# Expert weights streamed in 2 MB items through a ring of six slots instead of 1 MB items through twelve

### What is the reference?

```python
D_MODEL = 2048; SEQ = 256; N_EXPERTS = 16; EXPERT_FF = 1024; CAPACITY_FACTOR = 2
...
def expert_choice_ffn(h, w_router, w_gate, w_up, w_down):
    b, n, d = h.shape
    cap = CAPACITY_FACTOR * n // N_EXPERTS
    logits = jnp.einsum('bnd,de->ben', h, w_router).astype(jnp.float32)
    affinity = jax.nn.softmax(logits, axis=1)
    gates, idx = lax.top_k(affinity, cap)
    xe = jax.vmap(lambda hb, ib: hb[ib])(h, idx)
    hid = jax.nn.silu(jnp.einsum('becd,edf->becf', xe, w_gate)) * jnp.einsum('becd,edf->becf', xe, w_up)
    ye = jnp.einsum('becf,efd->becd', hid, w_down) * gates[..., None].astype(h.dtype)
    ...
```

### What was edited?

Items are 2 MB. Six slots are pairs of the old ones. A gate or up item is 512 rows, four neighbouring rows (16384 contiguous bytes) per partition, four items per matrix instead of eight; a down item is 512 rows of a half of the columns, in rows of 4096 bytes as before. The order of the model dimension on the partitions follows (`ffn_dims` with a stride of 4; `hid_dims` is added and not called), so router weights, norm weights and modulation columns are laid out with k=4. The matmuls are the same in number and shape. A slot is released, and refilled, when all of its 2 MB have been used. The first two of the four combine steps of an expert come after the third down item.

```diff
@@ -53,7 +53,12 @@
 
 def ffn_dims(k):
 
-    return slice(256 * (k // 2) + k % 2, 256 * (k // 2) + 256, 2)
+    return slice(512 * (k // 4) + k % 4, 512 * (k // 4) + 512, 4)
+
+
+def hid_dims(f):
+
+    return slice(256 * (f // 2) + f % 2, 256 * (f // 2) + 256, 2)
 
 
 def is_direct(b):
@@ -366,17 +371,21 @@
                     eng.wait_ge(kq_act, n_qq[b] + m - n_kq[b] + 1)
 
 
-    moe_slots = [4, 5, 6, 7] + sorted(range(4), key=lambda i: free_at[i]) + [8, 9, 10, 11]
+    moe_slots = [4, 6] + sorted((0, 2), key=lambda i: max(free_at[i], free_at[i + 1])) + [8, 10]
     RING = len(moe_slots)
+    ITEMS = 2 * RING
 
     m5_bank = (6, 7, 2, 6)
 
     def slot_buf(s):
         return ring[:, s, :] if s < 8 else (ring_b if s < 10 else ring_c)[:, s % 2, :]
 
-    wg_v = w_gate[0].rearrange("e (j p k) f -> e j p k f", p=P, k=2)
-    wu_v = w_up[0].rearrange("e (j p k) f -> e j p k f", p=P, k=2)
-    wd_v = w_down[0].rearrange("e (r k p) (j n) -> e j r p k n", p=P, k=2, n=1024)
+    def pair_buf(s):
+        return (ring[:, s:s + 2, :] if s < 8 else (ring_b if s < 10 else ring_c)[:, :, :]).rearrange("p a n -> p (a n)")
+
+    wg_v = w_gate[0].rearrange("e (j p k) f -> e j p k f", p=P, k=4)
+    wu_v = w_up[0].rearrange("e (j p k) f -> e j p k f", p=P, k=4)
+    wd_v = w_down[0].rearrange("e (r k p) (j n) -> e j r p k n", p=P, k=4, n=1024)
     win_v = w_in[0].rearrange("(k p) n -> p k n", p=P)
     wout_v = w_out[0].rearrange("(k p) n -> p k n", p=P)
     wmod_v = w_mod[0].rearrange("(k p) n -> p k n", p=P)
@@ -420,10 +429,10 @@
         def expert_item(e, i):
 
             s = moe_slots[i % RING]
-            what, j = i // 8, i % 8
-            dst = slot_buf(s).rearrange("p (k c) -> p k c", k=2)
+            what, j = i // 4, i % 4
+            dst = pair_buf(s).rearrange("p (k c) -> p k c", k=4)
             if what == 2:
-                src = wd_v[bass.ds(e, 1), j // 4, j % 4]
+                src = wd_v[bass.ds(e, 1), j // 2, j % 2]
             else:
                 src = (wg_v, wu_v)[what][bass.ds(e, 1), j]
             sp.dma_start(dst, src.rearrange("a p k f -> (a p) k f")).then_inc(ring_full[s], 16)
@@ -435,7 +444,7 @@
                 sp.wait_ge(ret_out, 8)
                 sp.wait_ge(ret_gated, 2)
             if s < 4:
-                _, b0, q0 = items[max(n for n in range(n_items) if slot[n] == s)]
+                _, b0, q0 = items[max(n for n in range(n_items) if slot[n] in (s, s + 1))]
                 sp.wait_ge(lo_split, CHUNKS * b0 + 4 * q0 + 4)
             if s == 8:
                 sp.wait_ge(chunk_used, CHUNKS * (NB + NO))
@@ -443,15 +452,15 @@
                 sp.wait_ge(r_pe, 1)
             expert_item(0, i)
         with sp.Fori(0, E - 1) as e:
-            for i in range(RING, RING + 24):
-
-                if i == 15:
-                    sp.wait_ge(moe_used, e * 24 + (i - RING + 2))
-                elif i != 16:
-                    sp.wait_ge(moe_used, e * 24 + (i - RING + 1))
-                expert_item(e + 1 if i >= 24 else e, i % 24)
-        for i in range(RING, 24):
-            sp.wait_ge(moe_used, 24 * (E - 1) + i - RING + 1)
+            for i in range(RING, RING + ITEMS):
+
+                if i == 7:
+                    sp.wait_ge(moe_used, e * ITEMS + (i - RING + 2))
+                elif i != 8:
+                    sp.wait_ge(moe_used, e * ITEMS + (i - RING + 1))
+                expert_item(e + 1 if i >= ITEMS else e, i % ITEMS)
+        for i in range(RING, ITEMS):
+            sp.wait_ge(moe_used, ITEMS * (E - 1) + i - RING + 1)
             expert_item(E - 1, i)
         for i, (t, half) in enumerate(((1, 0), (0, 0), (1, 1), (0, 1))):
             cs = slice(1024 * half, 1024 * half + 1024)
@@ -793,26 +802,29 @@
                 if ei:
                     pe.wait_ge(comb_add, g * 32 + (8 * ei + 1))
                 for m in range(2):
-                    for j in range(8):
+                    for j in range(4):
+                        i = 4 * m + j
+                        s = moe_slots[i % RING]
+                        w = pair_buf(s).rearrange("p (k c) -> p k c", k=4)
                         if ei == 0 and m == 0 and j == 0:
                             gather(g, 0)
                             gather(g, 1)
-                        if ei == 0 and m == 0:
-
-                            pe.wait_ge(xg_dve if j % 2 else xg_act, g * 4 + (j // 2 + 1))
-                        i = 8 * m + j
-                        s = moe_slots[i % RING]
-                        pe.wait_ge(ring_full[s], g * (16 * 8) + (fills[s] + 16 * (2 * ei + i // RING + 1)))
-                        w = slot_buf(s).rearrange("p (k c) -> p k c", k=2)
-                        for half in range(2):
-                            for kk in range(2):
-                                quad = 2 * ((j + half) % 2) + kk
-                                last = mm(bank[2 * m + half][32 * quad:32 * quad + 32, :],
-                                          xg[:, 2 * j + kk, CAP * ei:CAP * ei + CAP],
-                                          w[:, kk, 512 * half:512 * half + 512], start=j < 2, stop=j >= 6)
-                        last.then_inc(moe_used, 1)
-                        if ei == 0 and m == 0 and j < 6:
-                            gather(g, j + 2)
+                        for kp in range(2):
+                            if ei == 0 and m == 0:
+
+                                pe.wait_ge(xg_dve if kp else xg_act, g * 4 + (j + 1))
+                            if kp == 0:
+                                pe.wait_ge(ring_full[s], g * (16 * 8) + (fills[s] + 16 * (2 * ei + i // RING + 1)))
+                            for half in range(2):
+                                for kk in (2 * kp, 2 * kp + 1):
+                                    quad = (kk + 2 * half) % 4
+                                    last = mm(bank[2 * m + half][32 * quad:32 * quad + 32, :],
+                                              xg[:, 4 * j + kk, CAP * ei:CAP * ei + CAP],
+                                              w[:, kk, 512 * half:512 * half + 512], start=j == 0, stop=j == 3)
+                            if kp:
+                                last.then_inc(moe_used, 1)
+                            if ei == 0 and m == 0 and j < 3:
+                                gather(g, 2 * j + 2 + kp)
 
                 pe.wait_ge(g_ok, g * 4 + (ei + 1))
                 if ei == 0:
@@ -833,20 +845,20 @@
                 last.then_inc(summed, 1)
                 pe.wait_ge(hid_ok, g * 4 + (ei + 2))
                 pe.wait_ge(g_ok, g * 4 + (ei + 2))
-                for j in range(8):
-
-                    half, r = j // 4, j % 4
-                    s = moe_slots[(16 + j) % RING]
+                for j in range(4):
+
+                    half, r = j // 2, j % 2
+                    s = moe_slots[(8 + j) % RING]
                     pe.wait_ge(ring_full[s], g * (16 * 8) + (fills[s] + 16 * (2 * ei + 2)))
-                    w = slot_buf(s).rearrange("p (k c) -> p k c", k=2)
+                    w = pair_buf(s).rearrange("p (k c) -> p k c", k=4)
                     for n in range(2):
-                        for kk in range(2):
-                            quad = 2 * ((r + n) % 2) + kk
-                            last = mm(bank[2 * half + n][32 * quad:32 * quad + 32, :], hT[:, 2 * r + kk, :],
-                                      w[:, kk, 512 * n:512 * n + 512], start=r < 2, stop=r >= 2)
+                        for kk in range(4):
+                            last = mm(bank[2 * half + n][32 * kk:32 * kk + 32, :], hT[:, 4 * r + kk, :],
+                                      w[:, kk, 512 * n:512 * n + 512], start=r == 0, stop=r == 1)
                     last.then_inc(moe_used, 1)
-                    if j in (5, 6):
-                        combine(g, ei, j - 5)
+                    if j == 2:
+                        combine(g, ei, 0)
+                        combine(g, ei, 1)
                 combine(g, ei, 2)
                 combine(g, ei, 3)
 
@@ -870,8 +882,8 @@
         loads = [(small[:, 0:706], k_small), (nmc[:, :], nm), (nfc[:, :], nf),
                  (gnc[:, :], gn), (bcol[:, :, :], b_col), (dec[:, 0, :], dec_f.partition_broadcast(P)),
                  (dec[:, 1, :], dec_b.partition_broadcast(P)), (window[:, :], k_window),
-                 (wr[:, :, :].rearrange("p (j k) e -> p j (k e)", k=2),
-                  w_router[0].rearrange("(j p k) e -> p j (k e)", p=P, k=2))]
+                 (wr[:, :, :].rearrange("p (j k) e -> p j (k e)", k=4),
+                  w_router[0].rearrange("(j p k) e -> p j (k e)", p=P, k=4))]
         for dst, src in loads:
             act.dma_start(dst, src).then_inc(small_in, 16)
         for m in range(2):
@@ -1521,7 +1533,7 @@
             last.then_inc(og_ok, 1)
             for ei in range(4):
                 for m in range(2):
-                    dve.wait_ge(moe_used, g * 96 + (24 * ei + 8 * m + 8))
+                    dve.wait_ge(moe_used, g * 48 + (12 * ei + 4 * m + 4))
```

(6 more changed lines are left out.)

### Where does the old version spend its time?

How to read it: one execution, slowest core, us unless ns; L and a number is a source line. 1 busy time by engine, 2 the same in 40 slices (tenths; PEclk the granted TensorE clock), 3 DMA queues, 4 the chain that set the end, 5 groups by cost and what they waited for, 6 DMA issues and landing times.

```text
span 1773.8 us, 20240 instructions
## 1 busy us (share of the span) xinstructions
PE 1490.7 (84%) x7818; PEld 835.9 (47%) x7818; DVE 698.9 (39%) x1100; ACT 354.9 (20%) x622; POOL 99.5 (6%) x83
## 2 busy tenths in 40 slices
PE   2998999999999999989688788877787776888776
PEld 0557778877888777764133133211332121332212
DVE  1437776676767776652122022111211220222013
ACT  2433234233343345551000000000010000000001
POOL 0000000002331431000000000000000000000001
PEclk9999999999999999998877798678878887987686
DMA  9999657755647564588999999999999999999995
GB/s 340 386 357 294 218 202 251 279 180 201 239 164 262 202 248 166 182 323 310 419 418 415 416 420 416 416 417 420 415 415 418 418 416 416 419 418 415 417 420 228
DMA packets 155267, 593.24 MB, mean 334 GB/s; under 512 B 17838, under 2 KB 18214, under 8 KB 121390
## 3 DMA queue, kind: packets, MB, share of 16 engines
q1 hardware_dynamic: 144576, 580.95, 83.9%
q10 hardware_dynamic: 10606, 11.05, 2.0%
HBM read 589.80 MB, written 2.16 MB: 334 GB/s over the span
## 4 chain that ended last, share of the span: by engine, by line
PE 55%; DMA 32%; DVE 4%; SPq 3%; ACTq 2%; ACT 2%; issue 2%; POOL 0%; DVEq 0%; POOLq 0%
DMA ring<-in_w_up 13%; PE bank L529 8%; PE bank L531 7%; PE bank L530 7%; DMA ring_c<-in_w_up 7%; DMA ring_b<-in_w_down 6%; PE bank L845 5%; PE bank L780 4%; PE bank L810 4%; DMA ring<-in_w_gate 4%; SPq L429 3%; PE bank L831 3%; PE bank L525 2%; PE bank L527 2%; PE bank L526 2%; PE bank L771 2%
## 5 line engine op out<-in xcount | busy, mean ns | idle before, releaser
L810 PE MATMUL bank<-ring,xg 128*32 128x512 f32 x1536 | 237.0, 716 | 115.2 <-DMA ring<-in_w_up 55.2
L1236 DVE TENSOR_TENSOR whl<-ring,whl 128x512 fp32r<-128x512 f32 x280 | 213.5, 765 | 149.7 <-ACT whl L912 148.7
L912 ACT ACTIVATE whl<-ring 128x512 fp32r<-128x512 f32 x280 | 176.3, 630 | 303.7 <-PE bank L531 235.8
L529 PE MATMUL bank<-whl,uh 128*128 128x512 f32 x512 | 209.7, 410 | 4.9 <-DVE vv L1263 1.7
L531 PE MATMUL bank<-whl,ul 128*128 128x512 f32 x512 | 200.3, 391 | 0.0
L530 PE MATMUL bank<-whl,uh 128*128 128x512 f32 x512 | 200.2, 391 | 0.0
L1527 DVE COPY gup<-bank 128x512 f32<-128x512 f32 x32 | 22.1, 692 | 436.4 <-PE bank L810 436.4
L810 PEld LDWEIGHTS bank<-ring,xg 128*32 128x32 f32 x1536 | 36.4, 115 | 284.5 <-DMA ring<-in_w_up 137.0
L1219 DVE SCALAR_TENSOR_TENSOR part<-ring,csT,part 128x1024 f32<-128x1024 f32 x120 | 160.0, 1333 | 0.1
L1126 ACT ACTIVATE gup<-bank 128x512 f32<-128x512 f32 x32 | 18.7, 597 | 625.8 <-PE bank L810 625.8
L780 PE MATMUL bank<-yy,gcur 128*128 128x512 f32 x256 | 122.6, 611 | 14.2 <-DVE yy L1538 14.2
(11 more groups left out here) (224 smaller groups left out, 1481.1 us busy)
## 6 DMA issues: line engine op xcount, KB each, us to landing
ring<-in_w_gate SPq DMA_DIRECT2D x128, 1024.0 KB, 20.6
ring<-in_w_mod SPq DMA_DIRECT2D x96, 1024.0 KB, 7.2
ring<-in_w_up SPq DMA_DIRECT2D x64, 1024.0 KB, 23.8
ring<-in_w_down SPq DMA_DIRECT2D x64, 1024.0 KB, 24.0
ring<-in_w_in SPq DMA_DIRECT2D x54, 1024.0 KB, 5.3
ring_b<-in_w_up SPq DMA_DIRECT2D x32, 1024.0 KB, 26.7
ring_c<-in_w_up SPq DMA_DIRECT2D x32, 1024.0 KB, 26.0
ring_b<-in_w_down SPq DMA_DIRECT2D x32, 1024.0 KB, 19.1
```

Source lines behind the costliest of these rows:

```text
L529: mm(ps, hi[:, k, cols], wh, start=k == 0, stop=False)
L810: last = mm(bank[2 * m + half][32 * quad:32 * quad + 32, :], xg[:, 2 * j + kk, CAP * ei:CAP * ei + CAP], w[:, kk, 512 * half:512 * half + ...
L912: a(whl[:, cidx % (AHEAD + 1), 0, :], slot_buf(slot[n])[:, 512 * (k % 4):512 * (k % 4) + 512], ACT.Copy).then_inc(hi_split, 1)
L1236: v.tensor_tensor(whl[:, cidx % (AHEAD + 1), 1, :], slot_buf(slot[n])[:, 512 * (k % 4):512 * (k % 4) + 512], whl[:, cidx % (AHEAD + 1), 0, ...
```

### How fast was the old version?

| | |
|---|---|
| time, median of 3 runs | 1776.42 us (1772.39 to 1780.59) |
| time of the profiled execution | 1775.76 us |
| its span | 1773.8 us |
| TensorE (PE) busy | 1490.7 us, 84% |
| VectorE (DVE) busy | 698.9 us, 39% |
| ScalarE (ACT) busy | 354.9 us, 20% |
| moved by DMA | 593.24 MB, mean 334 GB/s |
| the chain that ended last | PE 55%, DMA 32%, DVE 4%, SyncE's queue 3% |

### What was predicted before the run?

The prediction took the DMA to bound the kernel while it streams the experts' weights, from about 820 us to 1756 us. It summed -11 + 2.1 + 1.1 to about -8 us, giving 1768 us, range 1759 to 1780 us.

### What happened to the run time?

Change in run time: +0.69%.

The changed kernel takes 1787.86 us (median of 10 runs, 1785.21 to 1791.58), the kernel before 1776.26 us: ratio 1.0069, 95% interval 1.0057 to 1.0082. It is slower by 11.6 us. Its profiled execution has a span of 1785.5 us.

The account below looks back on a forecast made before the run.

Parts of the forecast that it names:

- the rate: Expert weight stream: 16 KB gate and up rows need 4 fewer packets per megabyte per DMA engine, saving 11 us.
- the start: First ring refill of the expert stage: two old items must be used first instead of one, delaying the stream 2.1 us.
- the end: After the stream's last item: 16 matmuls instead of 8 remain, 1.1 us more.
- The strongest way to slower: Expert stream: wider rows give nothing, coarser release drains the queue in each of four groups; 1790 us; slower given 0.13.
- no gap would come later: Between the stream's start and end: items release in pairs, but several megabytes stay in flight, so no new gap.

### Why was the prediction wrong?

**The cause.** The changed kernel is slower because `ffn_dims`, which went from a stride of 2 to a stride of 4 floats to follow the new row layout, is also how TensorE reads its stationary operand in the mod sums (its sums over the partitions of the modulation vectors, ahead of the experts) and in the token gathers (at the start of each group of experts). Each of these 128x128 loads takes 329 ns instead of 196 ns. With the stride alone put back to 2 and everything else kept, the kernel took 1768.16 us instead of 1787.86 us; with the stride alone put into the kernel before, 1794.96 us instead of 1775.73 us. That is 19 to 20 us, against a gain of the wider rows of 8 to 11.5 us.

**The step that failed.** The prediction held that what counts is the rate of the stream, when it starts and what follows its last item, and summed these three alone: -11 for the rate, +2.1 for the start, +1.1 for the end, 1768 us. The term of the stationary reads was missing, though the diff shows the stride beside the view of the weights and the trace has a duration for each of these loads. The strongest way to slower that it named, items released too coarsely and rows that bring nothing, was not the way it went. Without the stride the kernel took 1768.16 us, beside 1768 us forecast: the rest of the sum held. That it held to 0.2 us is luck, for its terms are known to some 3 us at best (below).

**Where the 20 us act.** 12.5 us lie ahead of the experts: with the stride of 2 in the four mod sums alone the kernel took 1775.34 us. The traces agree: from the first mod sum to the first gather it is 494.7 to 494.9 us in the four kernels whose mod sums have a stride of 2, and 507.6 and 508.1 us in the two with 4, some 13 us more. There the projections keep TensorE busy, and what delays it delays all that follows. The first mod sum grew from 2.02 to 3.87 us, the others from 1.93, 1.98 and 1.93 us to 3.67, 3.66 and 3.66 us, 7.0 us in all. The other 6 us fit the clock. In the changed kernel the granted clock was 0.50 (the 1.2 GHz level) behind each of the four mod sums: from 312 to 315 us, 363.5 to 366, 428 to 434 and 503.5 to 509.5 us. In the kernel before it was 0.50 behind the third alone, from 422 to 424.5 us, and so it was in the three other kernels with mod sums at a stride of 2. That is some 15 us more at half the clock, by estimate up to some 7.5 us of loss, enough for the 6 us; no run took the clock apart from the loads. Before it fell behind the first one the engine had spent 3.87 us on slow loads with matmuls of two columns.

The other 7.2 us are in the expert stage (5.6 and 6.8 us from the first gather to the end, in the traces of the two kernels with slow gathers against the one without). A gather with its item takes 3.06 us instead of 2.13 us at the start of a group, the slots come free later, and the DMA has nothing to fetch. In the first 40 us its share was 0.67, and 0.79 with the stride put back. With 1 MB items the one trace with the stride of 4 shows 0.9 us there, so how much a ring of smaller items hides is open.

**Why 4 and not 2.** A run with loads of this shape at five strides gave 192 ns at 1 float, 198 ns at 2, 262 ns at 3, 329 ns at 4 and 335 ns at 8. So, for these loads, it is not the length of the stretch read that costs but how many floats a load takes from each 16 bytes: two or more are free, one is dear. The Trainium skill, page "Advanced Engine Details and Errata", section "SBUF Cachelines", says that SBUF has lines of 16 bytes and that two accesses to a line are needed to hide the memory's latency; the trace agrees, with these five numbers. One thing stays open: the transposes of the stream load at the same stride of 4 and take 211 ns against 209 ns before, so the rule alone does not decide every load; why they are spared was not tried.

**The rate: right in kind, its size known to 8 to 11.5 us.** The prediction worked out 11 us from 11 ns per packet, the difference between down and gate items. Measured were arrivals of 4.90 us per 2 MB against 4.97, which over the 128 gate and up items is 9 us. Between the kernels with 16 KB and with 8 KB rows in the same 2 MB items, both at a stride of 2, it was 11.5 us by the medians (1768.16 and 1779.68 us) and 8.2 us by the traces from the first gather on. The packets fell from 152196 to 135299 between these two, and 16384 of the difference are what was worked out (4 fewer per megabyte on each of 16 engines, 256 megabytes). That fewer packets per byte are the reason is worked out, not isolated; that the row size and not the transfer size does it is shown, since 2 MB items with 8 KB rows arrive every 4.95 to 4.98 us. The Trainium skill, page "DMA: Bandwidth & Descriptors", section "Where 436 GB/s comes from", puts the ceiling of the fabric at 435 GB/s, and 2.097 MB in 4.90 us are 428 GB/s here; the limit of about 358 GB/s per core that it gives for the HBM side, half of a stack's bandwidth, is passed in this trace of a kernel on one core.

**Start and end: right in kind.** Predicted were 2.1 us for a first refill that waits for 2 MB to be used and 1.1 us for the last item, 3.2 us together. 2 MB items with the rows and the stride of before took 1779.68 us, 4.0 us more than before, with an interval of 2.3 to 6.0 us. The end is 0.86 us of it. With the stride put back the first refill came 7.7 us after the first gather (802.0 to 809.74 us), before 5.3 us (802.83 to 808.17 us): 2.4 us later, beside 2.1 predicted. The refill of the second slot also waits for a third item (the two refills of up items span 8.86 us from 809.74 us), which the prediction did not see. Together they leave the DMA share of the first 40 us at 0.79 instead of 0.91, 4.8 us less with something to move; how much of the 4.0 us that is was not tried alone. That no gap would come later held with the stride put back; in the changed kernel one came at the start of the third group, where the stretch from 1315 to 1320 us has a DMA share of 0.72.

**The sum again**: +12.5 (mod sums) + 7.2 (gathers) - 11.5 (16 KB rows) + 4.0 (2 MB items) = +12.2 us, beside 11.6 us measured. These are the differences along one chain of kernels from before to changed, so they have to add up, and the sum tests nothing. What does test the cause is the other direction: the stride put into the kernel before cost 19.2 us, taken out of the changed kernel it brought 19.7 us.

### What carries over to other kernels?

When a layout changes for the DMA's sake, follow the new index through every engine that reads it, and price each read at its new stride; a stationary operand read at one float in 16 bytes loaded in 329 ns instead of 196 ns. In a stage that TensorE bounds, a few dozen slow loads far from the change can outweigh the gain in 128 transfers: 64 loads in the mod sums, with the clock behind them, cost 12.5 us here. What wider rows bring on a saturated stream can be read from the arrivals at two row sizes in the trace: 11 us were worked out so, 8 to 11.5 us measured. And an execution can lose several us ahead of the stage in question, 6.4 us in one trace here, so a difference of that size is read stage by stage too.

### What was not expected of the hardware?

- TensorE's load of a 128x128 float32 stationary operand: 192 ns packed, 198 ns at a stride of 2 floats, 262 ns at 3, 329 ns at 4, 335 ns at 8.
- The transposes' loads at a stride of 4 took 211 ns, as at 2 (209 ns).
- Each of four mod sums with loads of 329 ns was followed by a stretch at half the clock: 0.50 granted from 312 to 315 us, 363.5 to 366, 428 to 434 and 503.5 to 509.5 us. With loads of 196 ns only the third was, from 422 to 424.5 us in the kernel before.
